# Attention rounds and output projection of two layers: operand parts by group of heads, and w_ada tiles in other slots

### What is the reference?

```python
SEQ, D_MODEL, HEAD_DIM = 256, 2048, 128
def _layer(x, g_pre, g_post, w_in, ..., w_out, row, col):
    proj = _rms_norm(x, g_pre) @ w_in                      # q, k, v, gates, latents
    o_a = _dense_block_attention(qa, ka, va) * silu(a_g)   # 8 heads, 2 kv heads
    o_b = _dense_block_attention(q_full, k_full, vb) * silu(b_g)   # 4 heads from latents, part rotated
    o_c = _neighbourhood_attention(qc, kc, vc, rpb) * silu(c_g)    # 4 heads, with a bias table
    y = concatenate([o_a, o_b, o_c], axis=-1) @ w_out
    return x + _rms_norm(y, g_post)

def second_block(x, c, w_ada, b_ada, ...):
    mod = (silu(c) @ w_ada + b_ada).reshape(B, 6, 1, D)
    shift1, scale1, gate1, shift2, scale2, gate2 = moveaxis(mod, 1, 0)
    h = rmsnorm(x, g_norm_mix) * (1.0 + scale1) + shift1
    ...
```

### Which lines change?

- `rows_group` takes an order `place` of the operand's parts. In WO, unit s is multiplied with part `PLACE[s]` = 3, 2, 0, 1 of `hh`/`hl`, where heads 4s to 4s+3 are put: part 3 lies over `vB` and `qpe`, part 2 over `nbias`, part 0 over `prob`, part 1 over `probT`.
- ScalarE splits WO's first two weight units within the rounds (after rounds 2 and 3), writes the high parts of heads 0 to 7 ahead of the last `probT` copy, and those of the others as rounds end. VectorE takes the `probT` copy of round 6, and makes the first `wl` and the low part of heads 0 to 3 before the last gated products. The 14 dummy matmuls and TensorE's wait for the last gated product go.
- The transposes of the rotated queries write banks 2 and 3, behind the exponentials of round 1, and their copy is awaited before the scores of round 3.
- `w_ada` tiles: 2 instead of 8 in each layer's attention, 12 new ones in the token-major projection of the third block (`TM2`), one per unit; the slots of its column-major projection shift by one tile. The first take of the sums covers 32 columns.

```diff
--- before.py
+++ after.py
@@ -77,20 +77,23 @@
 ADA_UNIT = DM // 2
 ADA_UNITS = MODS * KD * 2
 
-ADA_TM, ADA_FM, ADA_ATT, ADA_WO = 20, 20, 8, 16
+ADA_TM, ADA_FM, ADA_ATT, ADA_WO = 20, 20, 2, 16
 ADA_LAYER = ADA_TM + ADA_FM + ADA_ATT + ADA_WO
-ADA_FM2, ADA_NSA, ADA_WO2 = 42, 6, 16
-A_FM2 = LAYERS * ADA_LAYER
+ADA_TM2, ADA_FM2, ADA_NSA, ADA_WO2 = 12, 42, 6, 16
+A_TM2 = LAYERS * ADA_LAYER
+A_FM2 = A_TM2 + ADA_TM2
 A_NSA = A_FM2 + ADA_FM2
 A_WO2 = A_NSA + ADA_NSA
 assert A_WO2 + ADA_WO2 == ADA_UNITS
 
-MOD_CUTS = (0, A_FM2 // 2, A_WO2 // 2, ADA_UNITS // 2)
+MOD_CUTS = (0, KD * 2, A_WO2 // 2, ADA_UNITS // 2)
 
 
 A_Q, A_K, A_V, B_CQ, C_V, B_CKV, B_KR, TM_W = 0, 1024, 1280, 1536, 2048, 2560, 2816, 3072
 QK_HEADS = 10
 ROUNDS = 8
+
+PLACE = (3, 2, 0, 1)
 TM_END = B_KR + 64 - (TM_G - 1) * 512
 
 GATE_CHUNKS = 16
@@ -464,7 +467,7 @@
                 pe.wait_ge(nl_done, l * 8 + 2 * (part + 1))
                 settle()
 
-            def rows_group(g, n, pair, cols=512, use=None, layer=None, after_first=None):
+            def rows_group(g, n, pair, cols=512, use=None, layer=None, after_first=None, place=(0, 1, 2, 3)):
 
                 pe.wait_ge(tm_free, n + 1)
                 for s in range(R):
@@ -476,8 +479,8 @@
                     for t in range(T):
                         tok = slice(t * P, (t + 1) * P)
                         for kk in range(4):
-                            w, k = slice(kk * 512, kk * 512 + cols), 4 * s + kk
-                            first, end = k == 0, k == KD - 1
+                            w, k = slice(kk * 512, kk * 512 + cols), 4 * place[s] + kk
+                            first, end = s == 0 and kk == 0, s == R - 1 and kk == 3
                             o = ps[:, 2 * pair + t, 0:cols]
                             mm(o, hh[:, k, tok], wh[:, s % 2, w], start=first, stop=False)
                             mm(o, hh[:, k, tok], wl[:, s % 2, w], start=False, stop=False)
@@ -612,14 +615,13 @@
                 last.then_inc(unit_done, 1)
                 pe.wait_ge(lat_done, 3 * l + 2)
                 settle()
+                pe.wait_ge(exp_done, ROUNDS * l + 2)
+                settle()
                 for h in range(4):
                     for t in range(T):
-                        last = pe.transpose(ps[0:64, 4 + h // 2, (h % 2) * SEQ + t * P:(h % 2) * SEQ + (t + 1) * P],
+                        last = pe.transpose(ps[0:64, 2 + h // 2, (h % 2) * SEQ + t * P:(h % 2) * SEQ + (t + 1) * P],
                                             qpe[:, t, h, :], ident)
                 last.then_inc(qpt_full, 1)
-                pe.wait_ge(qpt_done, l + 1)
-                pe.wait_ge(lat_done, 3 * l + 3)
-                settle()
 
                 for j in range(ROUNDS):
                     i, pair, buf = j // 2, 2 * (j % 2), j % 2
@@ -632,8 +634,14 @@
                     last.then_inc(t_full, 1)
                     if j < ROUNDS - 2:
                         pe.wait_ge(exp_done, ROUNDS * l + (j + 1))
+                        if j == 1:
+                            pe.wait_ge(qpt_done, l + 1)
+                            settle()
                         scores(j + 2)
                     pe.wait_ge(pt_done, ROUNDS * l + (j + 1))
+                    if j == 0:
+                        pe.wait_ge(lat_done, 3 * l + 3)
+                        settle()
                     if j >= 2:
                         pe.wait_ge(o_done, ROUNDS * l + (j - 1))
                     for hh2 in range(2):
@@ -645,10 +653,9 @@
                             last = mm(ps[:, 6 + buf, hh2 * SEQ:(hh2 + 1) * SEQ], v, probT[buf][:, hh2, kt, :],
                                       start=(kt == 0), stop=(kt == 1))
                     last.then_inc(pv_full, 1)
-                keep_awake(14, 4)
-                pe.wait_ge(o_done, ROUNDS * (l + 1))
                 for i in range(WO_G):
-                    rows_group(l * LAYER_G + (TM_G + FM_G + LAT_G + i), l * TM_N + (TM_G + i), i % 2, use=None if i else l)
+                    rows_group(l * LAYER_G + (TM_G + FM_G + LAT_G + i), l * TM_N + (TM_G + i), i % 2, use=None if i else l,
+                               place=PLACE)
                 keep_awake(40, 7)
 
 
@@ -1058,19 +1065,38 @@
                 act.wait_ge(unit_done, gl * R + 4)
                 f(vB, ps[:, 6:8, :], ACT.Copy).then_inc(lat_done, 1)
                 act.sem_inc(hi_done, R)
+                gw0 = l * LAYER_G + (TM_G + FM_G + LAT_G)
+
+                def high_heads(part):
+
+                    at = 4 * PLACE[part]
+                    f(hh[:, at:at + 4, :], OT[:, 4 * part:4 * part + 4, :], ACT.Copy).then_inc(hh_done, 1)
+
                 for j in range(ROUNDS):
-                    act.wait_ge(t_full, ROUNDS * l + (j + 1))
-                    f(probT[j % 2], ps[:, 4:6, :], ACT.Copy).then_inc(pt_done, 1)
                     if j < ROUNDS - 2:
+                        act.wait_ge(t_full, ROUNDS * l + (j + 1))
+                        f(probT[j % 2], ps[:, 4:6, :], ACT.Copy).then_inc(pt_done, 1)
                         exps(j + 2)
-                gw0 = l * LAYER_G + (TM_G + FM_G + LAT_G)
-                high(gw0, 0).then_inc(hi_done, 1)
+                    if j == 2:
+                        high(gw0, 0).then_inc(hi_done, 1)
+                    elif j == 3:
+                        next_high(gw0, 0)
+                act.wait_ge(pv_full, ROUNDS * l + 6)
+                act.wait_ge(o_done, ROUNDS * l + 4)
+                act.sem_inc(act_passed, 1)
+                high_heads(0)
+                high_heads(1)
+                act.wait_ge(t_full, ROUNDS * (l + 1))
+                f(probT[1], ps[:, 4:6, :], ACT.Copy).then_inc(pt_done, 1)
+                act.wait_ge(o_done, ROUNDS * l + 6)
+                high_heads(2)
                 act.wait_ge(o_done, ROUNDS * (l + 1))
-                high_operand(quarters(OT))
+                high_heads(3)
                 for i in range(WO_G):
                     g = l * LAYER_G + (TM_G + FM_G + LAT_G + i)
                     for c in range(R):
-                        next_high(g, c)
+                        if i or c:
+                            next_high(g, c)
                         if i and c < T:
                             act.wait_ge(tm_free, l * TM_N + (TM_G + i + 2))
                             f(lsquares[:, c, 0:512], Y[:, c, (i - 1) * 512:i * 512], ACT.Square,
@@ -1380,7 +1406,7 @@
                        (msq[:, 22:24], ssq[:, 22:24], 256)], msq, rsq, qrs_done)
                 modulation(l * (ADA_LAYER // 2) + ADA_TM // 2, ADA_FM)
                 l_att = l * (ADA_LAYER // 2) + (ADA_TM + ADA_FM) // 2
-                modulation(l_att, 2)
+                modulation(l_att, ADA_ATT)
 
                 pool.wait_ge(unit_done, l * (LAYER_G * R) + (TM_G + FM_G) * R)
                 pool.sem_inc(pool_passed, 1)
@@ -1389,7 +1415,6 @@
                 pool.wait_ge(c1_ready, 16)
                 nb8 = nbias.rearrange("p a b c -> p (a b) c")
                 pl.tensor_tensor(nb8, nb8, c1("nbr")[:, None, :].to_broadcast([P, 8, SEQ]), ALU.add).then_inc(bias_masked, 1)
-                modulation(l_att + 1, ADA_ATT - 2)
                 pool.wait_ge(o_done, ROUNDS * (l + 1))
                 pool.sem_inc(pool_passed, 1)
                 pool.dma_start(gpost, g_post[l]).then_inc(gpost_ready, 16)
...
@@ -1471,9 +1496,10 @@
             def quarters(src):
                 return [src[:, 4 * part:4 * part + 4, :] for part in range(4)]
 
-            def low_part(src, use, part):
-
-                k = slice(4 * part, 4 * part + 4)
+            def low_part(src, use, part, at=None):
+
+                at = part if at is None else at
+                k = slice(4 * at, 4 * at + 4)
                 dve.wait_ge(hh_done, use * 4 + (part + 1))
                 tt(hl[:, k, :], src, hh[:, k, :].bitcast(F32), ALU.subtract).then_inc(hl_done, 1)
 
@@ -1658,6 +1684,10 @@
                     st.done()
                     ts(nb[:, buf, 0:4], mx[:, buf, 0:4], -scale, None, ALU.mult).then_inc(nb_done, 1)
 
+                def low_heads(part):
+
+                    low_part(OT[:, 4 * part:4 * part + 4, :], l, part, PLACE[part])
+
                 def normalise(j):
                     buf = j % 2
                     dve.wait_ge(exp_done, ROUNDS * l + (j + 1))
@@ -1684,21 +1714,22 @@
                 dve.wait_ge(kpe_full, l + 1)
                 v.tensor_copy(kpT[0:64, :], ps[0:64, 7, 0:SEQ]).then_inc(kpe_done, 1)
                 normalise(0)
-                modulation(l_att, 2)
-                modulation(l_att, 3)
                 dve.wait_ge(qpt_full, l + 1)
-                v.tensor_copy(qpT[0:64].rearrange("p a b -> p (a b)"), ps[0:64, 4:6, :].rearrange("p a b -> p (a b)")).then_inc(qpt_done, 1)
+                v.tensor_copy(qpT[0:64].rearrange("p a b -> p (a b)"), ps[0:64, 2:4, :].rearrange("p a b -> p (a b)")).then_inc(qpt_done, 1)
                 dve.wait_ge(unit_done, gl * R + R)
                 dve.sem_inc(lo_done, R)
```

(42 more changed lines are left out.)

### What does the profiler show before the change?

One profiled execution on the slowest core, in us unless ns is written; L12 is line 12 of the kernel. 1 busy time (PEld: TensorE's weight loads), 2 busy tenths in 40 slices (PEclk: granted clock), 3 DMA queues, 4 the chain that ended last, 5 costly groups with the idle time before them and its releaser, 6 DMA issues. The chain is left out here.

```text
span 3138.0 us, 45090 instructions
## 1 busy us (share of the span) xinstructions
PE 2967.9 (95%) x16608; PEld 2536.4 (81%) x16608; DVE 2153.1 (69%) x2760; ACT 1279.5 (41%) x1552; POOL 156.7 (5%) x254
## 2 busy tenths in 40 slices
PE   6999899999899999899999899999999999999996
PEld 5888688888677888787898888888888878877785
DVE  5577666587664667777489588546885478888644
ACT  4343444343444334454333344434344434444333
POOL 0011001011010001010000000000000000000000
PEclk9999999999999999999999999999999999999998
DMA  7757386766574677246534344455445544444453
GB/s 279 282 210 274 148 281 225 264 223 242 191 257 167 234 282 286 101 143 225 183 139 160 143 174 174 181 193 186 162 174 188 191 169 176 172 170 180 169 192 120
DMA packets 99161, 620.51 MB, mean 198 GB/s; under 512 B 10992, under 2 KB 11120, under 8 KB 36208
## 3 DMA queue, kind: packets, MB, share of 16 engines
q1 hardware_dynamic: 70112, 509.88, 45.1%
q0 software_dynamic: 28944, 109.26, 9.7%
HBM read 616.99 MB, written 2.10 MB: 197 GB/s over the span
## 5 line engine op out<-in xcount | busy, mean ns | idle before, releaser
L1490 DVE TENSOR_TENSOR wl<-ring,wh 128x2048 fp32r<-128x2048 f32 x468 | 1065.8, 2278 | 739.3 <-ACT wh L932 459.5
L932 ACT ACTIVATE wh<-ring 128x2048 fp32r<-128x2048 f32 x468 | 892.9, 1908 | 1339.8 <-PE ps L499 679.1
L497 PE MATMUL ps<-hhl,wh 128*128 128x512 f32 x3200 | 1148.3, 402 | 27.0 <-DVE wl L1490 23.2
L499 PE MATMUL ps<-hhl,wl 128*128 128x256 f32 x3200 | 902.1, 282 | 0.0
L497 PEld LDWEIGHTS ps<-hhl,wh 128*128 128x128 f32 x3200 | 607.4, 190 | 171.3 <-DVE wl L1490 25.9
L499 PEld LDWEIGHTS ps<-hhl,wl 128*128 128x128 f32 x3200 | 611.2, 191 | 0.0
L482 PE MATMUL ps<-wh,hhl 128*128 128x512 f32 (+1 forms) x864 | 335.8, 389 | 11.0 <-DVE wl L1490 4.9
L483 PE MATMUL ps<-wl,hhl 128*128 128x512 f32 (+1 forms) x864 | 333.0, 385 | 0.0
L484 PE MATMUL ps<-wh,hhl 128*128 128x512 f32 (+1 forms) x864 | 332.9, 385 | 0.0
L1506 DVE SCALAR_TENSOR_TENSOR aring<-aring,BIG 128x1024 f32<-128x1024 f32 x192 | 233.2, 1219 | 23.2 <-DMA aring<-in_ada 21.6
L847 PE MATMUL ps<-wh,stage_h 128*128 128x512 f32 x768 | 205.8, 390 | 4.1 <-issue 1.9
(11 more groups left out here) (251 smaller groups left out, 3090.1 us busy)
## 6 DMA issues: line engine op xcount, KB each, us to landing
ring<-in_stream SPq DMA_DIRECT2D x480, 1024.0 KB, 4.8
aring<-in_ada POOLq DMA_DIRECT2D x192, 512.0 KB, 4.8
X<-in_x SPq DMA_DIRECT2D x1, 2048.0 KB, 11.8
BIG<-in_nbr_bias POOLq DMA_DIRECT2D x2, 1024.0 KB, 6.2
BIG<-in_g_post POOLq DMA_DIRECT2D x2, 1024.0 KB, 7.3
out<-X SPq DMA_DIRECT2D x2, 1024.0 KB, 4.0
BIG<-in_decays POOLq DMA_DIRECT2D x2, 768.0 KB, 5.1
BIG<-in_cond SPq DMA_DIRECT2D x1, 1024.0 KB, 13.8
```

The source lines that it names most:

```text
L497: mm(ps[:, 4 + c, :], wh[:, c % 2, w], hhl[:, k, :, :].rearrange("p a b -> p (a b)"), start=(k == 0), stop=False, skip_group_check=True)
L499: last = mm(ps[:, 4 + c, 0:SEQ], wl[:, c % 2, w], hh[:, k, :], start=False, stop=(k == KD - 1), skip_group_check=True)
L932: return nc.scalar.activation(o, i, func, **kw)
L1490: return tt(blocks(wl[:, c % 2, :], cols), blocks(ring[:, c, :], cols), blocks(wh[:, c % 2, :].bitcast(F32), cols), ALU.subtract)
```

### How fast was the old version?

| | before |
|---|---|
| median of 3 runs | 3141.88 us (3133.93 to 3142.23) |
| profiled execution, its own time | 3139.9 us |
| its span | 3138.0 us |
| mean granted TensorE clock | 0.981 |
| TensorE busy | 2967.9 us (95%) |
| VectorE busy | 2153.1 us (69%) |
| ScalarE busy | 1279.5 us (41%) |
| GpSimd busy | 156.7 us (5%) |

### Faster or slower?

New time over old: 0.9957, so close to no change.

| | before | after |
|---|---|---|
| median of 20 runs | 3143.12 us (3133.30 to 3151.58) | 3128.43 us (3121.54 to 3142.13) |
| profiled execution, its span | 3138.0 us | 3121.3 us |
| its mean granted TensorE clock | 0.981 | 0.980 |

The ratio is 0.9957, with a 95% interval of 0.9945 to 0.997: 14.7 us by the medians, faster by more than 0.3%. A second, later comparison of the same kernel gave 0.9958 (0.9944 to 0.9971).

The account below looks back on a forecast made before the run. TensorE bounds rounds 0 to 4, then short handoffs between ScalarE, VectorE and TensorE decide. Per layer 1.6 + 8 - 0.5 - 1.5 + 1 = 8.6 us, two layers 17 us: 3125 us, between 3115 and 3134.

Parts of the forecast that it names:

- The idle time at the head of the rounds goes, 1.6 us: Before the first transposes, TensorE's 1.63 us wait for VectorE's copy of the rotated queries goes: 1.6 us per layer.
- The tail brings 8 us: From round 6's product with v to the projection: first projection matmul near 374 instead of 382.31, 8 us earlier per layer.
- less 0.5 for ScalarE's early splits: Early weight splits put about 1.9 us into ScalarE's queue ahead of round 4's copy; 0.5 us reaches the tail.
- The last product was forecast 3 us sooner: At the tail, VectorE copies round 6's probabilities about 1.2 us sooner; the last product starts near 372.
- The late first tile costs 1 to 2 us: In the output projection, VectorE's first w_ada tile awaits its transfer ahead of unit 2's split: 1 to 2 us lost.
- the better clock returns 1 us: At the projection's start, the half-clock stretch behind the gap should shrink, worth 1 us per layer.
- The strongest rival: Without dummies, the projection's first 48 matmuls run at half clock, up to 11.5 us per layer: 3148 us; slower had 0.04.
- The twelve moved tiles fit and cost nothing: Twelve w_ada tiles moved to the next stage's token-major projection should fit, one per unit; no cost entered the sum.

### Why was the prediction right, and what it left out?

The forecast was 3125 us, 17 us faster; measured were 3128.43 against 3143.12 us, 14.7 us faster. The main cause of the measured gain is the one that was forecast. The output projection's operand and first weights are now made inside the last attention rounds, and the handoffs there are shorter. TensorE goes from the rotated queries' transposes to the first projection matmul in 44.5 to 46.1 us instead of 54.9 (first layer) and 53.2 (second). Both layers together, projection included, gain 19.8 us in one profile of the changed kernel and 17.1 in another. The new deal of `w_ada` tiles, which the forecast had at no cost, takes part of that back: folding one of them in earlier gave 8.2 us.

Compared at the same clock in round 6, the stretch to the first projection matmul is 8.7 to 8.8 us shorter in either layer. By the rows it divides into 1.8 us at the head, 1.3 us up to the last product with v, and 5.7 us behind it. Of the last, 3.8 us are the early operand, as the run without it showed. The other 1.9 us go with the first weight units split early; no run took that part, the copy of round 6 or the head by itself.

Point by point:

- **The idle time at the head of the rounds goes, 1.6 us.** Right. The first probability transposes follow the rotated queries' transposes after 0.87 us instead of 2.66.
- **The tail brings 8 us, less 0.5 for ScalarE's early splits.** Near, and with a little luck. From the first probability transposes to the projection it was 43.6 to 45.2 us instead of 52.2 in layer 0 and 50.6 in layer 1, a gain of 5.3 to 8.6 us. The spread is that of round 6's product, which ran at full clock (1.99 us) or wholly or partly at half clock (2.7 to 3.7 us). With full clock in both kernels the gain is 6.9 us, with half clock in both 7.0, where the sum had 7.5. The last product was forecast 3 us sooner, by the new copy; it came 1.3 us sooner at the same clock, and 2.9 only where the clock of round 6 differed. What lay behind it shrank from 7.3 to 1.6 us, a little more than forecast. The 0.5 us for the early splits came to nothing: they made round 4 wait 1.67 us, and round 5 started at the same 33.1 us as before.
- **Which part of the tail matters.** With the operand's parts written only behind the last round, and all else of the change kept, the kernel took 3137.38 us, ratio 0.9986, against 0.9957 for the full change: 9 us of the gain. The projection then started 5.43 us behind the last product with v instead of 1.64, and ran its first matmuls at half clock (0.63 us each). So making the operand's parts while the attention buffers come free one by one is the largest part that was measured: 3.8 us a layer in the timelines.
- **The late first tile costs 1 to 2 us, and the better clock returns 1 us.** Right in sign, with the wait somewhat too dear. The third unit waited 0.59 to 0.89 us, the eight half-clock matmuls at the projection's start were gone, and its whole length went from 89.0 or 89.1 us to 88.5 to 88.8.
- **The strongest rival, that TensorE falls to half clock in pieces of idle time without the dummy matmuls.** It did not come about in the projection: the gap that the dummies had bridged had itself gone, and the projection's second to fourth matmul took 0.40 us each, full clock. Its price was also set high: half-clock matmuls start 0.43 us apart and the others 0.23, so 48 of them would cost 9.6 us a layer, not 11.5.
- **The twelve moved tiles fit and cost nothing.** This step was wrong in its second half: the deal was looked at only where the tiles went, not where the slots shifted. With the new deal alone in the kernel before, the time was 3146.25 us, ratio 1.0017 (1.0005 to 1.0028): 5 us slower. The moved tiles do fit into the token-major projection. But the column-major projection that follows has its tiles shifted by one slot. It loses a wait of 4.02 us behind its first two groups, and gets a tile behind its last weight split, where VectorE waits 3.41 us for the transfer. That holds GpSimd's next load and the zeroing behind it, then the second half of the compression product by 1.01 us, and that half runs at half clock: 12.72 us instead of 7.2, half of the 14.4 us that all 128 matmuls take without a gap.

The price of that one tile was measured by itself. Folded in three slots earlier, it made the kernel take 3121.56 us where the unchanged one took 3129.79 on the same chip (ratios 0.993 and 0.9958): 8.2 us by the medians of 6 and 11 runs, whose intervals still touch. In the two profiles, whose spans are 13.0 us apart, the compression's stretch went from 30.5 to 23.2 us, at a mean granted clock of 0.83 instead of 0.64, and the sparse attention behind it from 125.0 to 118.8. The Trainium skill, "TensorE: Matmul & The Clock Gate", section "Terms", puts the penalty of throttled time at that time times one minus the share of pulses passed, so half of it here. The trace agrees: by an estimate from that rule, a mean of 0.64 over 30.45 us is 21.9 us at half clock (twice the missing 0.36), and 0.83 over 23.16 us is 7.9. Half of the difference is 7.0 us, of the 7.3 us measured.

So the total came near the forecast (14.7 us of 17) although a term was missing from it: in the two profiles the layers gave the forecast 17 us or up to 2.6 us more, and a part of the program that nobody changed was faster too. Behind the sparse attention the changed kernel's profiles are 6.4 and 3.4 us shorter than the one before, and no run says why.

What stays open: the sum of the parts is not closed. The new layer order with all tiles dealt as before should have beaten the full change by the 5 us that the deal costs alone; it took 3125.66 us, ratio 0.9955 (0.994 to 0.9971), which neither shows nor excludes that. With only the column-major slots dealt as before it was 0.9961 (0.9946 to 0.9976). That run brought back the wait inside the projection (3.02 us), which explains a part. The rest may be the spread of single runs, 20 us between the fastest and the slowest of the changed kernel, with mean granted clocks of 0.976 to 0.981; this isn't shown.

### What carries over to other kernels?

When an operand lies over buffers that come free one by one, order the contraction by when each buffer is done and each input part is made, and put the first part's split ahead of the last steps of the stage before. When work is dealt over slots, check every slot that shifts, not only those that gain or lose something: three tiles in a row from a ring of two wait for a transfer wherever they stand, and the place decides the price, here 4 us of stall inside a stage, or about 8 us at a stage's end, where other engines' programs queued behind it. In a profile, compare every stage between the two traces by its length and granted clock, because a loss of 8 us in a stage that nobody touched is invisible in the totals.

### What did the runs show of the hardware?

- A gap of 0.68 to 1.01 us in the middle of the compression's product, 128 matmuls of 60 columns, was followed by half clock: the 64 behind it took 12.7 to 13.9 us, the 64 ahead of it 7.25. So it was in all four profiles that had the gap (the changed kernel twice, the new deal alone, the late operand); in the four without it all 128 took 14.4 us. Why so short a gap sufficed here, while waits of 2.01 and 1.11 us in the attention rounds were sometimes followed by no half clock at all, isn't settled.
- The same code falls to half clock in one execution and not in another: the product of round 6 in layer 0, behind a wait of 2.0 us in both, took 1.99 us in one profile of the changed kernel and 3.36 in the other. In the five profiles with the operand made early, ten such products in all, eight ran wholly or partly at half clock (2.7 to 3.7 us). A single profile's gain of 1.6 us at such a place is no property of the code.
- The same 1280 matmuls of the column-major projection, with TensorE busy throughout and a granted clock of 0.99, took 224.4 us in one profile of the changed kernel and 228.5 in the other. So two executions can differ by 4 us in a stage without any wait or loss of granted clock that the profile shows.
